# Narrower bank waits for chunks and outer products, and two banks for the sample slot's chunks

**Profile.** How to read it: one execution, slowest core, us unless ns; L and a number is a source line. 1 busy time by engine, 2 the same in 40 slices (tenths; PEclk the granted TensorE clock), 3 DMA queues, 4 the chain that set the end, 5 groups by cost and what they waited for, 6 DMA issues and landing times.

```text
span 705.3 us, 14047 instructions; the slowest of 8 cores (700.6 to 705.3 us)
## 1 busy us (share of the span) xinstructions
PE 613.7 (87%) x4180; PEld 306.4 (43%) x4180; DVE 521.2 (74%) x1409; ACT 347.1 (49%) x561; POOL 336.9 (48%) x220
## 2 busy tenths in 40 slices
PE   0145786899999999999999899999999999999963
PEld 0122343444545554554454444444545454555431
DVE  1001276966987998899996569986988898889986
ACT  0030242755654665454566555745744674445441
POOL 4001032553644564566666026643644564456654
PEclk9998798999999999999999989999999999999995
DMA  8999997592644244436538766462453223323222
GB/s 164 195 179 177 180 231 217 148 259 59 197 103 97 83 113 97 97 87 197 177 87 194 261 183 199 124 191 83 140 159 97 83 83 83 83 83 84 76 83 105
DMA packets 67562, 97.68 MB, mean 138 GB/s; under 512 B 44032, under 2 KB 49408, under 8 KB 64928
## 3 DMA queue, kind: packets, MB, share of 16 engines
q1 hardware_dynamic: 60688, 81.58, 41.3%
q0 software_dynamic: 6800, 15.21, 13.7%
HBM read 79.99 MB, written 24.38 MB: 148 GB/s over the span
## 4 chain that ended last, share of the span: by engine, by line
PE 67%; another core or an unknown queue 10%; DVE 7%; DMA 5%; issue 4%; ACT 3%; SPq 1%; POOL 1%; DVEq 0%; POOLq 0%; ACTq 0%
PE ps L314 35%; PE ps L361 13%; PE ps L331 8%; DMA xt<-wout 4%; PE ps L387 2%; PE ps L349 2%; PE ps L471 1%; PE ps L422 1%; DMA xT_s<-srT 1%; ACT qaT L636 1%; PE ps L483 1%; PE ps L425 1%; PE ps L484 1%; DMA srs<-sld 1%
## 5 line engine op out<-in xcount | busy, mean ns | idle before, releaser
L361 PE MATMUL ps<-wog,mixT 128*128 128x512 bf16 x528 | 123.4, 388 | 7.2 <-DVE gS L1003 5.5
L1055 POOL TENSOR_TENSOR ot<-ot,lnw_bc 128x1024 f32<-128x1024 f32 x32 | 75.2, 2350 | 109.6 <-ACT ot L682 107.7
L1076 POOL TENSOR_TENSOR qkr<-rA,rB 128x1024 bf16<-128x1024 f32 x33 | 83.2, 2522 | 33.8 <-DVE rB L817 29.2
L361 PEld LDWEIGHTS ps<-wog,mixT 128*128 128x128 bf16 x528 | 52.1, 99 | 72.4 <-issue 13.4
L1063 POOL TENSOR_TENSOR scr<-scr,smalls_s 128x1 f32<-128x1 f32 x33 | 21.3, 647 | 126.8 <-DVE scr L880 126.8
L1057 POOL TENSOR_TENSOR ot<-ot,lnb_bc 128x1024 f32<-128x1024 f32 x32 | 75.7, 2366 | 5.2 <-DVE scr L839 0.4
L674 ACT ACTIVATE mixed<-rc,scr 128x128 bf16<-128x128 f32 x132 | 42.3, 391 | 59.6 <-POOL scr L1069 59.6
L918 DVE TENSOR_TENSOR Pr<-ps,maskR_s 128x512 bf16<-128x512 f32 x33 | 22.8, 691 | 63.7 <-PE ps L377 63.7
L314 PE MATMUL ps<-wsb_vr,hT 128*128 128x512 bf16 x264 | 65.0, 390 | 5.1 <-DMA wsb_vr<-w_vr 5.1
L314 PE MATMUL ps<-wsb_ga,hT 128*128 128x512 bf16 x264 | 64.0, 386 | 2.4 <-DMA wsb_ga<-w_ga 2.1
L314 PE MATMUL ps<-wsb_gr,hT 128*128 128x512 bf16 x264 | 63.2, 383 | 2.7 <-DMA wsb_gr<-w_gr 2.7
(11 more groups left out here) (153 smaller groups left out, 1116.2 us busy)
## 6 DMA issues: line engine op xcount, KB each, us to landing
xT_s<-xT SPq DMA_DIRECT2D x8, 2048.0 KB, 11.1
xt<-xp SPq DMA_DIRECT2D x32, 512.0 KB, 4.5
yp<-ot SPq DMA_DIRECT2D x31, 512.0 KB, 2.7
tabt<-tabs SPq DMA_DIRECT2D x33, 128.0 KB, 4.3
wog<-wada POOLq DMA_DIRECT2D x2, 1024.0 KB, 16.6
sld<-wada POOLq DMA_DIRECT2D x2, 1024.0 KB, 42.0
cch<-wada POOLq DMA_DIRECT2D x2, 1024.0 KB, 49.0
sld<-srT SPq DMA_DIRECT2D x8, 256.0 KB, 5.7
```

Of the source, the lines that this page charges most:

```text
L361: ins = e.matmul(bank(2 + nh), mixT[:, kc, :], wog[:, kc, nh * 512:(nh + 1) * 512], start=kc == 0, stop=kc == 7)
L1055: e.tensor_tensor(o, o, lnw_bc[:], ALU.mult).then_inc(p_lnw, 1)
L1076: e.tensor_tensor(qkr[:].rearrange("p h d -> p (h d)"), rA[:], rB[:], ALU.add).then_inc(p_qk, 1)
```

**Timings so far.**

| what | value |
|---|---|
| median of 3 runs | 707.84 us (707.74 to 709.5) |
| the profiled execution's own time, and the span of its slowest core | 706.85 us, 705.3 us |
| spans of the eight cores | 700.6 to 705.3 us |
| mean granted TensorE clock of that core | 0.968 |
| TensorE (PE) busy | 613.7 us, 87% |
| VectorE (DVE) busy | 521.2 us, 74% |
| ScalarE (ACT) busy | 347.1 us, 49% |
| GpSimd (POOL) busy | 336.9 us, 48% |
| share of PE in the chain of work that ended last | 67% |

**Reference program.**

```python
h = x * (1 + scale) + shift                       # scale, shift, gate from silu(c) @ w_ada + b_ada
q_a, k_a, v_a, g_a, q_r, k_r, v_r, g_r = split(h @ w_in)
o_a = sink_attention(q_a, k_a, v_a)               # window 128
# retention, one chunk of 128 (prompt) or 8 (sample), per head:
o_r   = (q_r k_r^T * decay_matrix) v_r + (q_r S) * q_decay
S_new = gamma**L * S + (k_r * k_decay)^T v_r      # the outer product
mixed = concat(o_a * silu(g_a), groupnorm(o_r) * gn_w * silu(g_r))
x = layernorm(alpha * x + gate * (mixed @ w_out))
```

**Patch.** The outer products of a slot waited until every chunk of the slots before had been copied out; after a slot with two chunks they now wait for all but the last, and the scores behind them wait for the rest. The third chunk of a slot waited for the second one's copy; it now waits for the first one's, the one that frees its bank. In the sample slot the chunks alternate between banks 7 and 1, and a chunk waits for the copy of the one before the last. The sample loop's two waits for the gated output (`v_gy0`, `v_gy`, banks 2 and 3) move from before the loop to the state product of item 0 and of item 1. In slot 15 ScalarE copies the sample keys (bank 4) ahead of the tanh of the gates.

```diff
+    SEVEN_BEFORE = [T_BEFORE[k] - (1 if len(TSLOT.get(k - 1, [])) == 2 else 0) for k in range(U + 1)]
...
         def part_of_chunk(index, part):
             if part == 0:
-                e.wait_ge(a_T, t_at(5, index) - 1)
+                e.wait_ge(a_T, t_at(5, index) - (1 if index == 0 else 2))
+                if index == 1:
+                    e.wait_ge(v_rot, at(SM + 1))
                 wait_h(5)
...
-                ins = e.matmul(bank(7), wt, hTg[1][:, kc, :], start=kc == 0, stop=kc == 7)
+                ins = e.matmul(bank(1 if index % 2 else 7), wt, hTg[1][:, kc, :], start=kc == 0, stop=kc == 7)
...
         def chunk_in_seven(u, index):
                 else:
-                    e.wait_ge(a_T, t_at(*todo[index]) - 1)
+                    e.wait_ge(a_T, t_at(*todo[0]))
...
                 score_matrix(u)
                 e.wait_ge(p_ks, at(u))
                 e.wait_ge(a_vr, at(u))
-                e.wait_ge(a_T, T_BEFORE[u])
+                e.wait_ge(a_T, SEVEN_BEFORE[u])
                 for h in range(4):
                     ins = e.matmul(bank(7, h * 128, (h + 1) * 128), ks_b[:, h, :], vr_b[:, h, :], start=True, stop=True)
                 ins.then_inc(t_dS, 1)
                 if u > 0:
                     e.wait_ge(v_mixA, u)
+                e.wait_ge(a_T, T_BEFORE[u])
                 scores(u, "c", t_Sc)
...
                 e.wait_ge(p_ks, at(u))
-                e.wait_ge(v_gy0, u)
-                e.wait_ge(v_gy, u)
                 for it in range(16):
...
                     ins.then_inc(t_us, 1)
-                    if it >= 2:
+                    if it == 0:
+                        e.wait_ge(v_gy0, u)
+                    elif it == 1:
+                        e.wait_ge(v_gy, u)
+                    else:
                         e.wait_ge(v_Snw, it - 1)
...
+                    if u == SM - 1:
+                        evacuate_T(*todo[1], 4)
                     tanh_gates(u + 1)
                     for index, (g, c) in enumerate(todo[1:]):
-                        evacuate_T(g, c, 4 if index == 0 else 7)
+                        if u != SM - 1:
+                            evacuate_T(g, c, 4 if index == 0 else 7)
...
                     if it >= 3 and it % 3 == 0:
-                        evacuate_T(5, it // 3 - 1, 7)
+                        evacuate_T(5, it // 3 - 1, 7 if it // 3 % 2 else 1)
```

**Forecast.** TensorE, running almost without gaps, was taken to set the time in the prompt slots; 3.0 us there plus 1.0 of 1.9 us around the sample slot, about 4 us off 707.84, gave 703.9 us, within 701.8 to 706.6.

**Outcome.** The kernel now needs 0.92% less time.

| | before | with the change |
|---|---|---|
| median of 5 runs | 709.22 us (707.74 to 710.25) | 703.06 us (699.76 to 748.61) |
| ratio, with 95% interval | | 0.9908 [0.9888, 0.9928] |
| the profiled execution's span, spans of the cores | 705.3 us, 700.6 to 705.3 | 700.9 us, 694.5 to 700.9 |

The ratio is 6.5 us of 709.22, with the interval 5.1 to 7.9 us.

The account below looks back on a forecast made before the run.

Parts of the forecast that it names:

- The waits of the prompt slots: Prompt slots: third chunk's wait, 1.6 us in two slots, and outer products' wait, 1.5 us over ten, go; together 3.0 us.
- The scores behind the outer products: Prompt slots: scores still need the last copy, but four outer products fill about that time, so nearly all 1.5 us goes.
- the 1.0 us that was counted: Around the sample slot: 1.0 us counted of 1.9 us in removed waits, expecting state loads to start sooner too.
- The way to be slower: Sample loop: faster front meets the same loads, TensorE idles, more lower clock, 709.5 us; slower by over 0.3% given 0.06.
- the same sum: Whole kernel: 3.0 us in prompt slots and 1.0 us around the sample slot, about 4 us off 707.84 us.

**Why the time fell, and what the forecast of 703.9 us had right and wrong.**

The change made the kernel faster by 6.5 us (interval 5.1 to 7.9), and the main cause is the prompt slots: ten slots became 0.31 us shorter and two 0.98 us, 5.1 us. With the two narrower waits there put in alone, the kernel was 5.0 us faster on one chip and 5.4 us on another. The forecast was about 4 us off and 703.9 us, in a range of 701.8 to 706.6; 703.06 us was measured. The direction and the place were right, one term was mis-sized, and one reason held only in part.

**The waits of the prompt slots: right in place, too small in size.** The forecast read 1.6 us for the third chunk and 1.5 us for the outer products from PE's waits, and let an idle stretch shorten the span "by nearly its own length", 3.0 us in all. This is the step that failed. The traces show 0.98 us less in each of two slots and 0.31 us less in each of ten, 5.1 us. A product of 128 columns is recorded as 0.22 us, and its successor starts 0.055 us later, so 0.16 us of each record lies under the next one. Behind a wait that overlap is lost, and it is not in the recorded idle time: 0.15 + 0.16 = 0.31, and 0.82 + 0.16 = 0.98. With twelve waits that is 1.9 us beyond the 3.1 that their rows showed. The idle time ahead of the weight loads had the whole: 4.2 us before and 1.2 us after for the outer products, 7.8 and 5.7 us for the keys' chunks.

The Trainium skill, "TensorE: Matmul & The Clock Gate", section "Step-by-step: what each phase is for", says that the drain of one matmul overlaps the fill of the next, so that only one that stands alone pays for its drain. Its section "Single matmul latency" puts the constant part of a lone matmul's latency, of which the drain is a share, at about 166 ns at the higher clock. The trace agrees, with 0.16 us between a record's length and its spacing, and with slots that shrank by that much more than the idle time.

**The scores behind the outer products: they took nothing over.** The forecast let the outer products' wait go "nearly all", as the scores behind them still need the last copy. No wait of the scores shows in the trace after, and the ten slots lost the full 0.31 us.

**The sample slot: about the 1.0 us that was counted, for a reason that held in part.** The key copy removed 0.44 us from slot 15, on every core. The loop itself started 1.2 us sooner and was 1.5 us ahead by item 11, and then lost more than half of it: at the last item it was 0.6 us ahead in the medians of the cores. The forecast expected the state loads to start sooner too, each behind an earlier item's store. They hardly did: in the medians of the cores the seven loads issued inside the loop started 0.0 to 1.0 us sooner in the slot, and on two of the eight cores all of them started later than the median of before. They landed too late for the faster loop, with the DMA engines at 0.9 to 1.0 of their time: on cores that kept the higher clock ScalarE waited 1.0 to 3.3 us for state loads before and 2.4 to 5.1 us after. With a 512 KB load, the next unit's input rows, taken out from between them, the last item of the changed loop came 0.8 us ahead of the old one's in the medians of the cores that kept the higher clock, so the head start was real and the loads took part of it. All in all the part around the sample slot was worth 0.7 us on one chip and 1.2 us on another, and neither number is far clear of its error.

**The way to be slower: it exists, and the change was not shown to feed it.** The forecast named it: the faster front runs into the same loads, and TensorE spends more of the slot at the lower clock. After the change the granted clock fell to 0.50, the level of 1.2 GHz, in the sample slot of five of eight cores, where the loop's products took over 0.5 us and not 0.38; before, it was two of eight. On the slowest core PE was busy for 3.79 of 5 us, and for the next 5 us the clock read 0.50. But with the prompt slots' part alone, whose loop is the old one, six of eight cores fell in one execution and seven in another, as against five and six in two with the whole change. Another core was busy for 3.82 of 5 us and kept 1.00; why one falls and another does not stays open.

**Why 703.9 was so near with a sum too small by 1.1 to 3.9 us.** It was counted from 707.84 us, the median of three runs; over five runs the kernel before took 709.22 us. With that start the same sum would have said 705.3 us. So part of the nearness is luck: a start that was 1.4 us too low made up for part of a gain that was forecast too small.

**What to carry to other kernels.**

Price a wait of TensorE by the idle time ahead of its weight loads, or by the spacing of product starts with and without the wait, and not by the idle time of the matmul row, which here left out 0.16 us of each wait: for a wait of 0.15 us that is half of the price. A wait that names more than the buffer it needs is worth looking for in every slot that repeats, for ten waits of 0.15 us each were worth 3.1 us here. Before a loop that lives on loads is made to start earlier, look at the loads: here 1.2 us at the loop's start left 0.6 us at its end, and one 512 KB load moved out of the loop gave the unchanged kernel 2.7 us, more than the whole rework of the loop's waits.

**What the runs showed of the hardware.**

- A row of products may show little idle time and still have lost more. Over the span the outer products' idle time in the PE rows was 1.5 us behind ten waits, and slots shrank by 3.1 us when they went. The Trainium skill, "Perfetto Trace Analysis", section "Identifying the Most-Contended Engine", holds the matmul row's busy share for a poor measure of how close a kernel is to its limit, as pipelined instructions look smaller there, and names the busy share of the weight loads as one of two better ones. Here neither share told much, with PE at 87% before and after and the weight loads at 43% and 44%, while the span fell by 4.4 us; the gaps ahead of the weight loads told the prompt slots' gain to 0.1 us.
- One load of 512 KB in the sample loop, the next unit's input rows, beside 256 KB loads and stores of states and with the DMA engines at 0.9 to 1.0 of their time, cost the kernel before 2.7 us, though no wait names it. The state load behind it landed after 4.9 to 7.2 us, and after 3.7 to 5.1 us once it was moved.
- TensorE's granted clock fell to 0.50 in the sample slot on none of eight cores in the one execution traced with that load moved in the kernel before, and on two, six and seven of eight in three executions with the same loop and the load where it was; with the changed loop and the load moved it still fell on three. So a transfer that no wait names can bear on whether a core spends part of a slot at half the clock; these few executions do not show by how much.
